# One signal for four window sums, constant loads on ScalarE's queue, and an earlier Silu in a two-block kernel

## The edit

Three edits. VectorE signals once after all eight window sums, and TensorE waits for that one signal ahead of the first product. The 24 constant loads are issued from ScalarE's queue, behind its two first loads and ahead of its first squares, and no longer from GpSimd's. The Silu, with the wait for the constants, stands ahead of the `projA` evacuations instead of behind them.

```diff
-        st["cmp1"] = Stage(dve_evac=6, banks_ready=4, act_evac=2)
+        st["cmp1"] = Stage(dve_evac=3, banks_ready=4, act_evac=2)
@@ TensorE
             s = st["cmp1"]
+            pe.wait_ge(s["dve_evac"].sem, s["dve_evac"].at(1))
             for kind in range(2):
                 for half in range(2):
-                    pe.wait_ge(s["dve_evac"].sem, s["dve_evac"].at(2 * kind + half + 1))
                     w = take()[0:HD, :].rearrange("p (j n) -> p j n", n=CMP_HID)
...
             for kind in range(2):
-                pe.wait_ge(s["dve_evac"].sem, s["dve_evac"].at(kind + 5))
+                pe.wait_ge(s["dve_evac"].sem, s["dve_evac"].at(kind + 2))
@@ ScalarE
             for name in FIRST:
                 act.dma_start({**const, **small}[name][:], dram[name]).then_inc(first_loaded, 16)
+            for name, dst in CONST_DST(const, small, dict(
+                    bmod=bmod, w2=w2sb, posT=posT, b1=b1c, b2=b2r, gate_b=gate_br, rope=ropeT, rope_cmp=rope_cmp,
+                    cmp_bias=cmp_bias, cmp_seen=cmp_seen, fold=fold)):
+                act.dma_start(dst, dram[name]).then_inc(const_loaded, 16)
...
             root("normM0", rstd_m)
+            act.wait_ge(const_loaded, CONST_LOADS * 16)
+            nc.scalar.activation(small["ccol"][:], small["ccol"][:], ACT.Silu).then_inc(st["mod"]["route_act"].sem, 1)
             act.wait_ge(st["normA0"]["rstd_ready"].sem, st["normA0"]["rstd_ready"].end)
             evac("projA", 4 * TC)
-            act.wait_ge(const_loaded, CONST_LOADS * 16)
-            nc.scalar.activation(small["ccol"][:], small["ccol"][:], ACT.Silu).then_inc(st["mod"]["route_act"].sem, 1)
@@ VectorE
                         ins = tt(out, u[:, g, a:a + N_CMP, :],
                                  posT[:, kind, 16 * a:16 * a + 16].unsqueeze(1).broadcast_to([HD, N_CMP, 16]), add)
-                    ins.then_inc(s["dve_evac"].sem, 1)
+            ins.then_inc(s["dve_evac"].sem, 1)
@@ GpSimd
-            for name, dst in CONST_DST(const, small, dict(
-                    bmod=bmod, w2=w2sb, posT=posT, b1=b1c, b2=b2r, gate_b=gate_br, rope=ropeT, rope_cmp=rope_cmp,
-                    cmp_bias=cmp_bias, cmp_seen=cmp_seen, fold=fold)):
-                pool.dma_start(dst, dram[name]).then_inc(const_loaded, 16)
```

## The program it belongs to

```python
def compress_blocks(u, pos_emb, w1, b1, w2, b2):
    n_cmp = (S - L_CMP) // CMP_STRIDE + 1                       # 15 blocks of 32 tokens, stride 16
    idx = jnp.arange(n_cmp)[:, None] * CMP_STRIDE + jnp.arange(L_CMP)[None, :]
    blocks = u[:, idx] + pos_emb[:, None, :]
    flat = blocks.transpose(0, 1, 3, 2, 4).reshape(B, n_cmp, G, L_CMP * dh)
    return jax.nn.gelu(flat @ w1 + b1) @ w2 + b2

def nsa_mixer(h, w_in, gate_b, cmp_pos, ...):
    proj = h @ w_in
    ...
    kc = rope(compress_blocks(k_cmp, cmp_pos[0], ...), cmp_end)
    vc = compress_blocks(v_cmp, cmp_pos[1], ...)
    gates = jax.nn.sigmoid(gate_logit + gate_b).reshape(B, S, N_MIX_HEADS, 3)
```

## Baseline

| what | value |
|---|---|
| time, median of 3 | 2277.95 us (2275.47 to 2285.14) |
| the profiled execution's own time | 2275.47 us |
| its span in the trace | 2273.7 us |
| TensorE busy | 1951.9 us (86%) |
| VectorE busy | 782.4 us (34%) |
| ScalarE busy | 692.3 us (30%) |
| GpSimd busy | 90.3 us (4%) |
| mean granted TensorE clock | 0.939 of full |
| chain that ended last | TensorE 67%, DMA 19%, VectorE 5%, issue 3%, ScalarE 3% |

### Its profile

The page is one execution under the profiler, slowest core; times in us unless marked ns, Lnnn a source line. Parts: engine busy times, 40 slices in busy tenths (PEclk is TensorE's granted clock), DMA queues, the critical chain, the costliest instruction groups (busy, mean ns, idle before and its releaser), DMA issues.

```text
span 2273.7 us, 30585 instructions
## 1 busy us (share of the span) xinstructions
PE 1951.9 (86%) x9799; PEld 1083.5 (48%) x9800; DVE 782.4 (34%) x1872; ACT 692.3 (30%) x1067; POOL 90.3 (4%) x105
## 2 busy tenths in 40 slices
PE   8899999999899999997876887786896967868884
PEld 4534777645467775554432433333773423323332
DVE  2273333312433334444322332324324323223334
ACT  1142000012400002131543544444002634434553
POOL 2000000000000000000000000000000000000000
PEclk9899999999999999998998998988898988988997
DMA  8674344534934443215899999996545999999993
GB/s 278 230 308 153 126 165 140 205 119 181 394 122 150 155 156 148 117 42 205 322 421 383 361 412 394 413 415 251 214 185 217 387 420 377 412 421 384 409 397 130
DMA packets 84026, 609.19 MB, mean 268 GB/s; under 512 B 16225, under 2 KB 16545, under 8 KB 21745
## 3 DMA queue, kind: packets, MB, share of 16 engines
q1 hardware_dynamic: 72368, 595.03, 66.3%
q0 software_dynamic: 10720, 11.05, 1.4%
q10 hardware_dynamic: 864, 2.19, 0.2%
HBM read 613.45 MB, written 19.92 MB: 279 GB/s over the span
## 4 chain that ended last, share of the span: by engine, by line
PE 67%; DMA 19%; DVE 5%; issue 3%; ACT 3%; DVEq 2%; SPq 1%; ACTq 0%; POOLq 0%
PE ps L835 26%; PE ps L1228 15%; PE ps L1081 13%; DMA big<-in_w_up 8%; PE ps L1093 6%; DMA big<-in_w_gate 5%; DMA big<-in_w_down 4%; PE ps L1230 3%; PE ps L849 3%; ACT big L1703 2%; DVEq L2412 1%; PE ps L1257 1%; DMA c_res<-f_rows,big 1%; DVE hT L2418 1%; PE ps L1220 1%
## 5 line engine op out<-in xcount | busy, mean ns | idle before, releaser
L1228 PE MATMUL ps<-big,hT 128*32 128x512 f32 x3072 | 724.5, 628 | 144.7 <-ACT big L1703 140.6
L1230 PE MATMUL ps<-big,hT 128*32 x1536 | 723.2, 627 | 0.0
L1703 ACT COPY big<-big 128x1024 f32 x384 | 394.8, 1046 | 504.0 <-DVEq L2400 264.7
L2407 DVE TENSOR_SCALAR big<-big 128x1024 f32 x384 | 261.7, 692 | 663.8 <-PE ps L1230 421.8
L1228 PEld LDWEIGHTS ps<-big,hT 128*32 128x32 f32 x3072 | 200.9, 114 | 545.6 <-DVE big L2407 278.0
L1081 PE MATMUL ps<-hT,big 128*128 128x256 f32 x1408 | 311.1, 379 | 0.0
L835 PE MATMUL ps<-big,hT 128*128 128x512 f32 (+4 forms) x792 | 297.8, 534 | 5.6 <-ACT hT L1631 3.4
L1081 PEld LDWEIGHTS ps<-hT,big 128*128 128x128 f32 x1408 | 267.2, 190 | 52.4 <-issue 18.2
L835 PEld LDWEIGHTS ps<-big,hT 128*128 128x128 f32 x792 | 143.1, 193 | 149.6 <-issue 140.2
L835 PE MATMUL ps<-big 64*30 64x256 f32 (+14 forms) x704 | 147.1, 476 | 29.8 <-DVE big L2357 8.3
L1230 PEld LDWEIGHTS ps<-big,hT 128*32 128x32 f32 x1536 | 165.3, 114 | 4.0
(11 more groups left out here) (346 smaller groups left out, 1167.9 us busy)
## 6 DMA issues: line engine op xcount, KB each, us to landing
big<-in_w_down SPq DMA_DIRECT2D x128, 1024.0 KB, 15.9
big<-in_w_gate SPq DMA_DIRECT2D x128, 1024.0 KB, 12.1
big<-in_w_up SPq DMA_DIRECT2D x128, 1024.0 KB, 13.1
big<-in_dense SPq DMA_DIRECT2D x45, 2048.0 KB, 9.3
big<-in_dense SPq DMA_DIRECT2D x52, 1536.0 KB, 6.5
big<-in_dense SPq DMA_DIRECT2D x5, 1024.0 KB, 7.8
big<-y_rows SPq DMA_DIRECT2D x4, 1024.0 KB, 5.8
f_rows<-big ACTq DMA_DIRECT2D x4, 512.0 KB, 8.9
```

Of the source, the lines that this page charges most:

```text
L1228: nc.tensor.matmul(ps[g * SLOTS:(g + 1) * SLOTS, bank, :], xT[:, k, g * SLOTS:(g + 1) * SLOTS], side[:, g - 1, quarter % 2, at:at + BW], s ...
L1230: return nc.tensor.matmul(ps[0:SLOTS, bank, :], xT[:, k, 0:SLOTS], experts3[:, bass.ds(here, 1), kind * CH + row:kind * CH + row + BW] .re ...
L1703: nc.scalar.copy(side[:, 1, quarter % 2, :], experts3[:, bass.ds(there, 1), lo:lo + QW] .rearrange("p a n -> p (a n)")).then_inc(s["side2_ ...
L2407: ts(side[:, 0, quarter % 2, :], experts3[:, bass.ds(there, 1), lo:lo + QW].rearrange("p a n -> p (a n)"), 1.0, None, mult).then_inc(s["si ...
```

## Measured

The kernel now needs 0.68% more time.

| what | before | after |
|---|---|---|
| time, median of 6 | 2277.68 us | 2294.48 us |
| ratio (95% interval) | | 1.0068 (1.0055 to 1.0083) |
| span of the profiled execution | 2273.7 us | 2289.4 us |
| mean granted TensorE clock | 0.939 | 0.938 |

The kernel is 0.7% slower, 16.8 us by the medians. The prediction said 2282 us, within 2276 to 2289 us.

A forecast was written before the change was run, and what follows sets the result against it. TensorE was taken to bound the kernel where the change acts; +4.5 us from the joint signal's wait and clock and +0.5 us crowding gave +5 us on 2277.95 us, so 2283 us. It predicted 2282 us, range 2276 to 2289 us.

The forecast's parts named there:

- The moved loads: Ahead of ScalarE's first squares: 24 issues of about 0.45 us, some 11 us, hidden because the squares aren't needed before 31.64 us.
- crowding: At the start: sooner constants may crowd the first weights, which TensorE awaits until 12.37 us; +0.5 us allowed.
- The wait for the joint signal: Before the compression products at about 90 us: TensorE waits for six more window sums of 0.475 us, 2.85 us.
- The clock loss that the prediction put on the joint signal: In the 128 compression products, starting near 93.5 us after a longer pause: all at half clock, 1.7 us more.
- The rival by which half clock lasts through the compressed attention: From 110 to 130 us: half clock lasts, about 8 us more, giving some 2291 us; chance of slower 0.09.
- The earlier Silu: On ScalarE: Silu and table load (1.28 us) leave a spot that waited anyway and delay an evacuation nobody awaits: 0.

## Review

### Why the prediction was wrong

**The moved loads were priced at 24 short issues that ScalarE's idle time hides, and that is the step that failed.** The prediction took 0.45 us for each, some 11 us in all, called them hidden, and allowed 0.5 us for crowding. They took 42 us, and TensorE stood for 8.98 us in the end. With only these loads moved, the kernel took 2288.40 us against 2278.01 us, +10.4 us (ratio 1.0046, 1.0031 to 1.0060). This is the main cause of the slowdown, 10.4 of 16.8 us.

**The issue time was read from a row at the program's start.** The 0.45 us came from the second load of the program. In the changed kernel nine constant loads went at about that price, and later ones took up to 11.03 us, while the weight stream and these loads kept the DMA engines full (share 1.02 from 6.4 to 43.7 us). Issued at 49.6 us instead, between two weight loads, the same loads took 15.1 us and the kernel 2276.35 us, as before the change. The profile also shows what changed in kind: ScalarE's queue moved 864 packets before and 4256 after, 3392 more, while GpSimd's had 800 fewer, for the same 0.87 MB. The page's part on DMA queues for the kernel before (packets, MB, share of 16 engines; q0 is GpSimd's, q10 ScalarE's):

```profile
q0 software_dynamic: 10720, 11.05, 1.4%
q10 hardware_dynamic: 864, 2.19, 0.2%
```

And for the changed kernel:

```profile
q0 software_dynamic: 9920, 10.18, 1.3%
q10 hardware_dynamic: 4256, 3.06, 0.5%
```

So the same data went in four times as many packets on the new queue, some 260 bytes each (0.87 MB by 3392), beside weight packets of about 9.6 KB (13.78 MB in 1440 packets in the first 50 us). Whether the size of the packets has a part in the long issues was not tried.

The Trainium skill, page "DMA: Bandwidth & Descriptors", section "Queues, rings and completion order", says that each DMA engine takes turns between the queues that have work, a packet at a time. The trace fits that, one KB landing after 37.5 us beside the weights and 1.8 us while the weight stream paused, but no run here shows the turns themselves. The same page of the Trainium skill, section "Issuing engines are not separate DMA queues", says that issuing from several engines saves only the time to issue, which is usually small beside the DMA itself. Here it was not small: 42 us of ScalarE's time, and for `posT` 11.03 of the 22.9 us from the start of its issue to its landing.

**The slack was taken from the engine that was delayed, not from those behind it.** The prediction looked at where ScalarE itself was next needed, an evacuation at 31.64 us. But VectorE's program asked for ScalarE's squares first and copied the transposed memory rows out of PSUM, TensorE's output memory, afterward. TensorE writes its next projection products there, and waited for these copies at 43 us. An 11 us delay would have passed under that, by an estimate from the trace before: first squares at about 16 instead of 4.81 us, and the norm done at about 23 instead of 12 us, ahead of the copies at 28.54 us. A 40 us delay (first squares at 45.01 us) did not. TensorE stood 8.98 us, and then took 2.5 us more for the same products, at 0.50 and 0.70 of full clock until 58 us. With the loads left on ScalarE's queue and only VectorE's two steps exchanged, ScalarE was held until 43.98 us just the same, the pause was gone, and the kernel took 2277.18 us.

**The wait for the joint signal was right.** The prediction had TensorE wait for six more window sums, 2.85 us. The traces have 2.68 us, and the joint signal alone cost 2.5 us (ratio 1.0017, 1.0004 to 1.0029).

**The clock loss that the prediction put on the joint signal is not shown to come from it.** It added 1.7 us because the old trace's first products ran at 0.91 of full clock, 2.4 GHz, before falling to half, 1.2 GHz; by its own rows that would be 1.3 us (1.64 us times 0.91 by 0.50, less 1.64 us). That was one execution. With the joint signal the 128 products took 13.88 us in both kernels that have it. With a signal for each combination they took 12.01, 12.64, 13.35 and 13.85 us in four kernels: a kernel without the joint signal can run them at half clock as well (0.52 and 0.50 in the last of these). The median with the joint signal alone, +2.5 us, is about the wait by itself, but its interval, 0.9 to 6.6 us, leaves room for a clock loss of that size. The rival by which half clock lasts through the compressed attention did not come true either, though the time of 2291 us that it gave is near the measured one. In that stretch the clock was 0.62 (124.5 to 138 us) and then 0.75 (138.5 to 145 us) in the changed kernel, and 0.64 (109.7 to 123 us) and then 1.00 (123.7 to 130 us) before. The 32 products that open the second part took 5.61 us in the changed kernel, and 5.71 to 5.78 us in the four kernels with parts of the change or moved steps, three of them without the joint signal; the 4.13 us of the kernel before stand alone.

**The earlier Silu was priced at nothing, and the trace agrees.** Its table load now delays the first evacuation on ScalarE to 54.20 us, and TensorE runs without a pause from 52.11 to 89.81 us. It was not tried alone.

**What stays open.** The loads and the joint signal alone add up to 12.9 us by medians, 0.63% by ratios, against 16.8 us and 0.68% for the whole change. The ratios' intervals cover the gap. In the traces the changed kernel begins the first feed-forward products 3.79 us behind the kernel with the loads alone (241.17 against 237.38 us). From the transposes per head to the first compression product it takes 2.59 us more, and for the 128 products 1.87 us more, while its transposes begin 0.50 us sooner. So in these two executions the joint signal's wait and the clock make up about that difference; how much of the clock is chance, and whether the Silu has a part, was not tried.

### What to carry to other kernels

An issue price read from a queue's first loads is not the price of later ones beside a saturated weight stream, as 0.45 and 11.03 us show here: before loads move to the queue of a computing engine, ask how many there are and what the DMA engines are busy with at that time. An engine held by its issues delays everything that waits for it, so follow the waits over the next two engines in program order, and price the slack there. Where a late result is not needed yet, exchanging two steps on the engine that asks for it can hide the whole delay: here one exchange took the kernel with the moved loads from 2288.40 to 2277.18 us.

### What the runs showed of the hardware that was not expected

Issuing one DMA from ScalarE took between 0.34 and 11.03 us. While the weight stream paused, 15 issues in a row took 0.34 to 0.76 us each; beside the stream the first nine constant loads took about 0.5 us and later ones up to 11.03 us. Loads issued from GpSimd in the same crowded stretch took about 0.54 us each and landed after 5.3 to 15.9 us. The Trainium skill, page "DMA: Bandwidth & Descriptors", section "Issuing engine by pattern", calls the queues of SyncE and ScalarE generally faster; beside the weight stream here, ScalarE's landed the same loads after up to 37.5 us.
